# First chunk of a hybrid decoder step: mixing to the first two expert lists for 128 tokens alone, expert steps from the first list on, chunks written out

## The chip, the cores and the metric

The kernel runs on one core of one Trainium2 chip. The metric is device time in microseconds: the median of three runs before the change is 3288.98 us (3286.86 to 3291.66). Times inside an execution come from one profiled run of 3286.92 us, counted from the first instruction.

## The reference

The step takes 1024 prompt tokens (one sequence) and 8 sample tokens, each 1024 wide, all in float32. One layer:

```
h = rmsnorm(x);  u, xl, yl, ga, gb = split(h @ w_in)      # w_in 1024 x 3584
a = s5_branch(u)            # complex diagonal scan over time, GLU
b = rglru_branch(xl, yl)    # conv of width 4, gated scan over time
x = x + (sigmoid(ga) * (a @ w_proj_a) + sigmoid(gb) * (b @ w_proj_b)) @ w_out
x = x + peer(rmsnorm(x));   y = rmsnorm(x)
```

`peer` picks, for each token and each of 8 heads, 16 of 16384 experts: queries `q = xn @ w_q`, scores of two halves against 128 keys each, the best 16 of each half, the best 16 of their 256 sums, and a softmax over those. Then `sum_k softmax_k * gelu(u_k . xn) * v_k`, where u_k and v_k are rows of 1024 floats from two tables in memory. That is 128 rows of u and v for every token.

## The kernel before

**Tiling.** The prompt is worked in four chunks of C = 256 tokens (the last one with the 8 sample tokens). A chunk's *trunk* is everything from the first norm to the query scores, with channels on the partitions; then eight *lists* (one a head) are made on VectorE by `topk` (L1156), for two tiles of 128 tokens at once. A list gives 16 columns of expert numbers for each of the two tiles.

**Expert steps.** Each column of a tile is one *gather*: GpSimd's indirect DMA fetches one row of u and v (8 KB) for each of 128 tokens, 1 MB in all, into one of UV = 8 buffers of a ring (`gather`, L557). An expert *step* takes PAIR = 2 gathers: VectorE forms the dot products (`dots`, L1240), ScalarE the gelu and the weight, and a diagonal matrix of it (`weigh`, L610), TensorE multiplies the v row by that diagonal and sums in PSUM (`values`, L1493). For some steps VectorE adds one of the two v rows itself (`on_dve`, L134, and `row`, L1250), which spares TensorE that row. A chunk has BC = 128 steps, the first 64 for the first tile. GpSimd waits for the list (idx_ok) and for the buffer's last reader before each gather.

**Order.** Each engine runs the trunk of one chunk and the expert steps of the chunk before interleaved, by an order written out by hand: `upto(t)` issues expert steps up to place t of 128. The first OLD = 96 places run the last 96 steps of the chunk before beside the trunk (mixing at place 53, output 62, second norm 71, lists from 81 on, six places each); the last OWN = 32 run the chunk's own first steps beside its remaining lists. Chunk 0 has no chunk before it, so nothing is issued until place 96, which VectorE reaches in the third list. Chunks 1 and 2 are the two turns of a loop (`Fori`) on TensorE, VectorE, ScalarE and SyncE, with waits against counters kept in registers; on GpSimd the loop spans chunks 0 to 2. Because the chunk number is a register in the loop, it loads and norms 264 columns for the next chunk in both turns.

**Weights.** SyncE streams the trunk's weights, 72 tiles a chunk (28 of w_in, 4 of GLU, 8 mixing, 8 output, 16 query; the tiles are 512 KB, GLU's 256) through a ring of four slots; the tile for a slot is loaded when TensorE has finished the *unit* that used it (L451). Mixing (L1590) takes one tile of 128 output channels for all 256 tokens a unit, output (L1601) one tile of the contraction; a residual, a second norm and transposes (L1612) follow, then queries (`project`, L1425) and scores (L1630).

Of the kernel before, what the change touches and what calls it, by code (L numbers as in the profile page):

```python
# [48 lines left out]
OLD = BC - OWN  # L49
SLOT = 2 * HEADS * TOPK  # L50
# [7 lines left out]
EVACS = 56  # L58

# [62 lines left out]

def final_stage(c, s, prev):
# [7 lines left out]
    return c, 0, None  # L131


def on_dve(i):  # L134
# [7 lines left out]
def pe_slots(i):  # L142

    if i < 0:
        return pe_slots(SLOT + i) - pe_slots(SLOT)
    return sum(not on_dve(j) for j in range(i))


def dve_slots(i):

    return i - pe_slots(i)
# [7 lines left out]
def columns(c):  # L159

    return C if isinstance(c, int) and c < CH - 1 else N


def need(engine, semaphore, value):

    if not isinstance(value, int) or value > 0:
        engine.wait_ge(semaphore, value)


def interleaved(steps, done):  # L170

    def upto(t):
        while done[0] < t:
            next(steps)
            done[0] += 1
    return upto


def spread(batches, c, cp):

    if cp is not None:
        yield from batches(cp, OWN, BC, None)
    yield from batches(c, 0, OWN, cp)


def paced(batches, c, cp):

    return interleaved(spread(batches, c, cp), [OLD if cp is None else 0])

# [20 lines left out]
def build(nc, i_, o_):  # L210

    with ExitStack() as ctx:
# [117 lines left out]
        w8 = R.take(HEADS, NS)  # L330
        sS = xc.rearrange("p a b -> p (a b)")[:, 0:4 * NKEY].rearrange("p (a b) -> p a b", a=4)
# [59 lines left out]
        pool_at = sem("pool_at")  # L391
        dve_at = sem("dve_at")
        act_at = sem("act_at")
        sp_at = sem("sp_at")
# [48 lines left out]
        def _(sp):  # L443
            sp.dma_start(hT[:, :, 0:C], i_["xT"][:, :, 0:C]).then_inc(x_in, 16)
            weights = [i_["w_in"][m] for m in range(28)] + [i_["w_glu"][m] for m in range(4)] \
                + [i_["w_ab"][m] for m in range(8)] + [i_["w_out"][m] for m in range(8)] \
                + [i_["w_q"][m] for m in range(16)]

            def load_weights(l):
                width = weights[l].shape[1]  # L450
                sp.dma_start(ring[:, l % RING, 0:width], weights[l]).then_inc(slot_in[l % RING], 16)  # L451
# [6 lines left out]
            for l in range(RING):  # L458
                load_weights(l)
            sp.dma_start(bd, i_["lru_bd"]).then_inc(bd_in, 16)  # L460

            def wait(semaphore, value):
                sp.wait_ge(semaphore, value)
                sp.sem_inc(sp_at, 1)

            def load_x(c, last):

                wait(lru_ok, QT * (c + 1))
                if not (isinstance(c, int) and c == 0):
                    wait(y_out[0], 16 * c)  # L470
                sp.dma_start(acc[0], i_["x_tok"][bass.ds(c * C, P), :]).then_inc(tok_in, 16)
                sp.dma_start(x_tok[:, 0], i_["x_tok"][bass.ds(c * C + P, P), :]).then_inc(tok_in, 16)
                if last:
                    sp.dma_start(x_tok[0:NS, 1], i_["x_tok"][SEQ:TOK, :]).then_inc(tok_in, 16)

            def chunk(c, last):

                for l in range(RING, SLOTS):
                    if l == 52:
                        wait(x2_ok, 4 * (c + 1) + (2 if last else 0))  # L480
                        if last:
                            sp.dma_start(nfs, i_["norm_final"].partition_broadcast(P)).then_inc(nfs_in, 16)
                            wait(hn_ok, 2 * CH + 1)
                            sp.dma_start(hn_dram, hns[0:NS]).then_inc(hns_out, 16)
                        else:


                            n = columns(c + 1)
                            sp.dma_start(hT[:, :, 0:n], i_["xT"][:, :, bass.ds((c + 1) * C, n)]).then_inc(x_in, 16)
                    if l == 48:  # L490
                        sp.wait_ge(mix_ok, KT * (c + 1))
                        sp.dma_start(nffn, i_["norm_ffn"].partition_broadcast(P)).then_inc(nf_in, 16)
                    if l >= 48 and l % 2 == 0:
                        h = (l - 48) // 2
                        need(sp, s_mm, HEADS * c + h - 1)
                        sp.dma_start(kb[:, h % 2], i_["keys"][:, 2 * h:2 * h + 2, :]).then_inc(key_in[h % 2], 16)

                    sp.wait_ge(unit, UNITS * c + slot_unit(l - RING) + 1)
                    load_weights(l)
                    if l == 40:  # L500
                        load_x(c, last)
                if not last:
                    for l in range(RING):
                        sp.wait_ge(unit, UNITS * c + slot_unit(SLOTS - RING + l) + 1)
                        load_weights(l)

            chunk(0, False)
            with sp.Fori(0, CH - 2) as cp:
                chunk(cp + 1, False)
            chunk(CH - 1, True)  # L510
# [30 lines left out]
        def _(pool):  # L541
# [19 lines left out]
            def wait_free(c, i):  # L561

                if on_dve(i - UV):
                    pool.wait_ge(v_dve, dve_slots(SLOT) * c + dve_slots(i - UV) + 1)
                else:
                    pool.wait_ge(v_pe, pe_slots(SLOT) * c + pe_slots(i - UV) + 1 + UV)
                pool.sem_inc(pool_at, 1)

            def gathers(c, first, last):

                for i in range(first, last):
                    if i < SLOT // 2 and i % TOPK == 0:
                        pool.wait_ge(idx_ok, HEADS * c + i // TOPK + 1)
# [1151 lines left out]
```

## Time and profile before

| | |
|---|---|
| median of three runs | 3288.98 us |
| profiled execution | 3286.92 us, its span 3285.1 us |
| TensorE / VectorE / ScalarE / GpSimd busy | 2701.7 / 2500.6 / 966.8 / 1201.7 us |
| bytes moved by DMA | 1240.72 MB, of them 1082.20 MB gathered expert rows |
| mean granted TensorE clock | 0.929 |

Busy time is the time in which an engine has an instruction running. The DMA share is the mean busy share of the core's 16 DMA engines; a value of 1 means that more transfers only wait longer. A row of the timeline reads: start, duration, engine, line, operation, what it writes and reads, count, and in brackets how long the engine had been idle and what ended that. A float32 matmul stands as two instructions.

### The profile page before, as it was taken

What the parts mean: (1) busy time and instruction counts of PE and PEld (TensorE: products, weight loads), DVE (VectorE), ACT (ScalarE), POOL (GpSimd) and SP (SyncE); (2) the same over time, 40 slices, a digit from 0 to 9 for tenths busy, and PEclk for the clock granted to TensorE, in tenths of its full rate; (3) what the DMA queues carried; (4) which work ended last, traced back from release to release, by engine and by line L of the source; (5) the groups of instructions that cost most, each with busy time, mean ns of one, the idle gap of its engine ahead of it and who ended that gap; (6) DMA issues with size and microseconds to landing.
All of it is one profiled execution on the core that took longest, in us unless ns stands there. A gap on an engine that the chain in (4) does not pass through costs nothing.

```text
span 3285.1 us, 34164 instructions
## 1 busy us (share of the span) xinstructions
PE 2701.7 (82%) x8888; PEld 1525.6 (46%) x8888; DVE 2500.6 (76%) x5840; ACT 966.8 (29%) x2980; POOL 1201.7 (37%) x1048
## 2 busy tenths in 40 slices
PE   7996988888878888898868989889889996666566
PEld 6764545555334445555435445556534452222122
DVE  6827888887678887887668888888677887666764
ACT  2102332322134432322124432232123433222223
POOL 0001443344344443344343334333344433444443
PEclk9998999999999999999999999999999998777789
DMA  4255999999999999999999999999999998999998
GB/s 135 84 157 191 411 420 417 369 420 418 418 413 386 419 415 379 393 404 419 418 417 384 420 419 393 420 386 392 393 404 406 419 407 333 421 407 422 422 421 339
DMA packets 205500, 1240.72 MB, mean 378 GB/s; under 512 B 27608, under 2 KB 36184, under 8 KB 73200
## 3 DMA queue, kind: packets, MB, share of 16 engines
q0 software_dynamic: 148608, 1082.20, 80.3%
q1 hardware_dynamic: 54176, 147.73, 12.2%
q10 hardware_dynamic: 2512, 8.52, 0.7%
q8 instruction: 73, 1.20, 0.1%
q14 instruction: 131, 1.07, 0.1%
HBM read 1233.81 MB, written 4.55 MB: 377 GB/s over the span
## 4 chain that ended last, share of the span: by engine, by line
DMA 40%; PE 23%; DVE 21%; issue 7%; ACT 3%; DVEq 3%; POOL 2%; ACTq 1%; POOLq 0%
DMA arena<-in_uv,arena 40%; PE psum L1504 11%; DVE arena L1247 9%; PE psum L1425 7%; DVE arena L852 4%; DVE arena L844 3%; ACT arena L599 2%; PE psum L1601 2%; POOL arena L558 2%; DVE arena L1093 1%; PE psum L1590 1%; DVE arena L1134 1%; PE psum L1438 1%; PE psum L1411 1%; PE psum L1458 0%
## 5 line engine op out<-in xcount | busy, mean ns | idle before, releaser
L1504 PE MATMUL psum<-arena 128*128 128x512 f32 x3152 | 1600.9, 652 | 511.0 <-ACT arena L599 470.2
L558 POOL DMA_INDIRECT arena<-in_uv,arena x1032 | 1197.7, 1161 | 2056.0 <-PE psum L1504 1260.2
L1247 DVE CUSTOM_DVE_ANT_0 arena<-arena 128x1024 f32<-128x1024 f32 x1024 | 1236.5, 1223 | 519.9 <-DMA arena<-in_uv,arena 481.2
L1504 PEld LDWEIGHTS psum<-arena 128*128 128x128 f32 x3152 | 615.1, 204 | 1356.2 <-ACT arena L599 682.4
L599 ACT ACTIVATE arena<-arena 128x1 f32<-128x1 f32 (+4 forms) x2471 | 696.2, 313 | 1763.8 <-DVE arena L1247 1543.0
L1425 PE MATMUL psum<-arena 128*128 128x256 f32 (+1 forms) x2944 | 681.0, 386 | 17.5 <-DVE arena L852 6.2
L1425 PEld LDWEIGHTS psum<-arena 128*128 128x128 f32 x2944 | 564.1, 193 | 159.9 <-issue 69.3
L852 DVE SCALAR_TENSOR_TENSOR arena<-arena 128x1024 f32<-128x1024 f32 (+5 forms) x479 | 404.1, 851 | 79.5 <-ACT arena L599 38.7
L844 DVE TENSOR_TENSOR arena<-arena 128x256 f32<-128x256 f32 (+9 forms) x831 | 284.3, 382 | 23.3 <-issue 1.2
L599 ACT ACTIVATE arena<-psum 128x256 f32<-128x256 f32 (+6 forms) x261 | 106.2, 418 | 502.9 <-PE psum L1425 486.3
L599 ACT ACT_TABLE_LOAD x108 | 138.6, 1283 | 3.8 <-PEq L1707 0.8
L1601 PE MATMUL psum<-arena 128*128 128x512 f32 (+1 forms) x288 | 128.8, 593 | 1.4 <-DVE arena L852 1.4
L1590 PE MATMUL psum<-arena 128*128 128x256 f32 (+1 forms) x512 | 117.7, 386 | 1.1 <-DVE arena L852 1.1
L1590 PEld LDWEIGHTS psum<-arena 128*128 128x128 f32 x512 | 98.9, 194 | 27.3 <-issue 13.0
L1601 PEld LDWEIGHTS psum<-arena 128*128 128x128 f32 (+1 forms) x288 | 51.4, 181 | 75.8 <-issue 75.8
L1247 DVE DVE_READ_ACCUMULATOR2_ANT arena<- 128x1 f32 x1024 | 83.5, 82 | 3.7 <-issue 3.7
L1093 DVE TENSOR_TENSOR_SCAN arena<-arena 128x64 f32<-128x64 f32 x256 | 68.9, 331 | 3.0
L844 DVE TENSOR_TENSOR arena<-psum,arena 128x512 f32<-128x512 f32 (+1 forms) x73 | 52.1, 749 | 17.7 <-PE psum L1438 10.4
L1438 PEld LDWEIGHTS psum<-arena 32*128 32x128 f32 x512 | 50.1, 191 | 23.6 <-issue 21.6
L1438 PE MATMUL psum<-arena 32*128 32x128 f32 x512 | 56.2, 288 | 1.6 <-DVE arena L844 1.6
L1458 PE MATMUL psum<-arena 128*32 128x128 f32 x512 | 51.5, 279 | 5.3 <-DVEq L1122 5.3
L1458 PEld LDWEIGHTS psum<-arena 128*32 128x32 f32 x512 | 40.3, 111 | 14.6 <-issue 6.7
(88 smaller groups left out, 851.9 us busy)
## 6 DMA issues: line engine op xcount, KB each, us to landing
arena<-in_w_in SPq DMA_DIRECT2D x112, 512.0 KB, 7.9
arena<-in_w_q SPq DMA_DIRECT2D x64, 512.0 KB, 11.0
arena<-in_uv,arena POOLq DMA_INDIRECT x1032, 12.4
arena<-in_w_ab SPq DMA_DIRECT2D x32, 512.0 KB, 8.5
arena<-in_w_out SPq DMA_DIRECT2D x32, 512.0 KB, 7.9
arena<-in_w_glu SPq DMA_DIRECT2D x16, 256.0 KB, 7.2
arena<-in_x_tok SPq DMA_DIRECT2D x8, 512.0 KB
arena<-in_keys SPq DMA_DIRECT2D x32, 128.0 KB, 7.4
```

The source lines that it names most:

```text
L558: pool.indirect_dma_start(uvring[:, r], None, i_["uv"], bass.IndirectOffsetOnAxis(column, 0)).then_inc(uv_in[r], 16)
L599: return nc.scalar.activation(out, in_, f, **kw)
L844: return V.tensor_tensor(out, a, b, op)
L852: return V.scalar_tensor_tensor(out=out, in0=a, scalar=s1, in1=b, op0=op0, op1=op1)
L1093: V.tensor_tensor_scan(v, mag2[:, j:j + 1].to_broadcast([P, SEG]), v, start, ALU.mult, ALU.add)
L1247: V.tensor_tensor_reduce(out=u, in0=u, in1=hn[i // (SLOT // 2)], scale=1.0, scalar=0.0, op0=ALU.mult, op1=ALU.add, accum_out=dots_[:, b % ...
L1425: ins = mm(PB[u % 2][:, 0:n], w[:, P * t:P * t + P], rhs[:, t, 0:n], start=(t == 0), stop=(t == k - 1))
L1438: ins = mm(SB[j % 2][:, 2 * SEG * part:2 * SEG * part + 2 * SEG], wT[o:o + 32, QT * (2 * r + part) + q], uS[o:o + 32, q, 2 * SEG * r:2 * S ...
L1458: ins = mm(YB[q % 2][o:o + 32, 2 * SEG * r:2 * SEG * r + 2 * SEG], cT[:, 2 * r + part, j], hb[jp % 2][:, part, jj, 0:2 * SEG], start=False ...
L1504: ins = mm(PV[:, half], dg[:, PAIR * (b % 2) + k], uvring[:, i % UV, at:at + 512], start=(i % (SLOT // 2) == 0), stop=(pe_slots(i + 1) == ...
L1590: ins = mm(MIXB[m % 2][side][:, 0:n], w[:, 512 * side + P * t:512 * side + P * t + P], src[:, t, 0:n], start=(t == 0), stop=(t == QT - 1))
L1601: ins = mm(OUTB[t][half][0:rn], hT[:, k, r0:r0 + rn], w[:, 512 * half:512 * half + 512], start=(k == 0), stop=(k == KT - 1))
```

## The change

Chunk 0 ends differently (`first_lists` on TensorE, VectorE and ScalarE, `first_chunk` on SyncE):

- Mixing, output, residual, second norm, transposes, queries of heads 0 and 1 and their scores are done for its first 128 tokens alone. The lists of these two heads are made for that tile; the other 128 tokens' mixing runs between, and their output, norm and transposes after.
- The weights of mixing and output are loaded a second time for the other 128 tokens, and the first four query tiles again at the end, where the two heads' lists for the second tile are made as a ninth list. The tiles of chunk 0 become 84. The second norm's weights and the first two heads' keys have a copy of their own, loaded into the last two buffers of the gather ring.
- Gathers start with the first list; expert steps start inside the second one. Chunk 0 has 48 own steps, not 32, and so chunk 1's trunk runs beside 80 steps of chunk 0, not 96 (`steps_at`). `on_dve` gives VectorE 49 rows in chunk 0 (before: 59).
- The loops are gone: each engine's program has the four chunks one after the other, waits are against constants, and the norm of chunk 2 has 256 columns. The counters that each wait raised (pool_at, dve_at, act_at, sp_at) are gone.

`norm_row` waits for all 16 mixing units. In the diff, the name after @@ is the engine.

```diff
+OWN0 = 48
+U_MIX0, U_OUT0, U_MIX1, U_Q0, U_OUT1, U_Q1, UNITS0 = 40, 48, (56, 57, 58, 59, 62, 63, 66, 67), (60, 64), 68, 76, 92
+def at0_q(h):
+    return OLD + 6 * (h - 1)
...
 def on_dve(i):
-    step = i // PAIR % BC
-    if step < 32 or step >= 108:
+    c, step = divmod(i // PAIR, BC)
+    first, whole, last = (32, 82, 108) if c else (48, 90, 111)
+    if i < 0 or step < first or step >= last:
         return False
-    return i % 2 == 1 and (step >= 82 or step % 3 != 2)
+    return i % 2 == 1 and (step >= whole or step % 3 != 2)
...
+def steps_at(c, t):
+    old = BC - own(c - 1) if c else OLD
+    return t * old // OLD if t <= OLD else old + t - OLD
...
+            weights0 = trunk + mix + out + mix[0:4] + query[0:2] + mix[4:6] + query[2:4] + mix[6:8] + out \
+                + query[4:16] + query[0:4]
@@ SyncE @@
+            def first_chunk():
+                for l in range(RING, SLOTS0):
+                    if l == 28:
+                        sp.dma_start(nffn0, i_["norm_ffn"].partition_broadcast(P)).then_inc(nf0_in, 16)
+                        sp.dma_start(kb0, i_["keys"][:, 0:4, :]).then_inc(key0_in, 16)
+                    if l == 64:
+                        norm_row(0)
+                        keys(2, 0)
+                        keys(3, 0)
+                    if l == 72:
+                        next_columns(0)
...
+                    slot_free(0, l)
+                    load_weights(0, l)
+                    if l == 40:
+                        load_x(0, False)
...
             def gathers(c, first, last):
...
+                    if c == 0 and i == UV - 2:
+                        pool.wait_ge(s_mm, 2)
@@ VectorE @@
+            def first_lists(upto):
+                for m in range(KT):
+                    mix(m, U_MIX0 + m, early, MIXB[m % 2])
...
+                residual(0, P)
+                mean(0, 0)
+                scale(0, 0, nffn0, nf0_in)
+                for m in range(5):
+                    mix(m, U_MIX1[m], late, MIXB[m % 2])
+                dve.wait_ge(s_ev, 1)
+                for piece, _ in enumerate(topk(0, P, 1, lambda t: gn[:, 0], lambda t: idxn[:, 0])):
+                    if piece < 3:
+                        m = piece + 5
+                        mix(m, U_MIX1[m], late, MIXB[m % 2])
+                dve.sem_inc(idx_ok, 1)
+                dve.wait_ge(s_ev, 2)
+                for piece, _ in enumerate(topk(1, P, 1, lambda t: gn[:, 1], lambda t: idxn[:, 1])):
+                    if piece == 1:
+                        upto(OLD + 1)
+                        dve.wait_ge(unit, U_OUT1 + KT)
+                        residual(1, P)
+                    elif piece == 3:
+                        upto(OLD + 2)
+                        mean(1, 1)
+                dve.sem_inc(idx_ok, 1)
+                upto(OLD + 3)
+                scale(1, 1, nffn, nf_in)
+                for h in range(2, HEADS + 1):
+                    upto(at0_q(h))
@@ TensorE @@
+            def first_lists(upto):
...
+                for k in range(KT):
+                    out(0, U_OUT0 - 8 + k, k, [(0, P, 0)])
+                for m in range(3):
+                    mix1(m)
+                pe.wait_ge(hn_ok, 1)
+                transposes(0, P, lambda k: psum[:, k // 4, P * (k % 4):P * (k % 4) + P]).then_inc(tr_ok, 1)
+                mix1(3)
+                pe.wait_ge(tr_ev, 1)
...
+                for h in range(2):
+                    for s in range(2):
+                        query(U_Q0[h] + s, s, early, U_MIX0 + 2 * h)
+                    mix1(4 + 2 * h)
+                    if h:
+                        mix1(7)
...
+                    if h == 0:
+                        mix1(5)
+                pe.wait_ge(mix_ok, 2 * KT)
+                for k in range(KT):
+                    out(0, U_OUT1 - 8 + k, k, [(1, P, P)])
+                upto(OLD + 3)
+                pe.wait_ge(hn_ok, 2)
+                transposes(1, P, lambda k: psum[:, 4 + k // 4, P * (k % 4):P * (k % 4) + P]).then_inc(tr_ok, 1)
...
-            chunk(0, None, False)
-            with pe.Fori(0, CH - 2) as cp:
-                chunk(cp + 1, cp, False)
-            chunk(CH - 1, CH - 2, True)
+            for c in range(CH):
+                chunk(c, c == CH - 1)
```

## Rows read from the trace of the kernel before

**Rows 1.** The page: span, and busy time of each engine

```profile
span 3285.1 us, 34164 instructions
PE 2701.7 (82%) x8888; PEld 1525.6 (46%) x8888; DVE 2500.6 (76%) x5840; ACT 966.8 (29%) x2980; POOL 1201.7 (37%) x1048
```

**Rows 2.** The page: 40 equal slices, granted clock in tenths, DMA rate

```profile
PEclk9998999999999999999999999999999998777789
GB/s 135 84 157 191 411 420 417 369 420 418 418 413 386 419 415 379 393 404 419 418 417 384 420 419 393 420 386 392 393 404 406 419 407 333 421 407 422 422 421 339
```

**Rows 3.** Windows by stage: busy us of each engine, clock, DMA

```profile
core 0: us, PE busy (x) PEld busy (x) DVE busy (x) ACT busy (x) POOL busy (x), PEclk, DMA share, GB/s
0.00:186.00 186.00, 158.94 (x1040) 133.63 (x1040) 132.64 (x387) 38.26 (x74) 4.00 (x16) 0.94 0.34 106
186.00:345.00 159.00, 122.33 (x459) 84.86 (x460) 89.09 (x321) 31.30 (x72) 16.93 (x17) 0.90 0.60 209
345.00:486.00 141.00, 120.72 (x352) 63.10 (x351) 125.76 (x398) 57.47 (x173) 61.71 (x53) 1.00 1.01 418
486.00:770.00 284.00, 250.97 (x965) 159.85 (x964) 237.44 (x457) 79.71 (x259) 111.93 (x95) 0.96 0.99 404
770.00:970.00 200.00, 156.75 (x459) 84.29 (x458) 132.14 (x209) 47.56 (x155) 81.59 (x67) 0.93 1.01 416
970.00:1060.00 90.00, 80.40 (x243) 45.06 (x242) 78.05 (x245) 34.67 (x99) 34.91 (x30) 0.98 0.96 390
1232.00:1262.00 30.00, 23.22 (x80) 13.64 (x79) 16.47 (x33) 7.72 (x26) 5.75 (x6) 0.94 0.87 332
```

**Rows 4.** Timeline of GpSimd: the first, the eighth and the ninth gather

```profile
284.23 1.09 POOL L558 DMA_INDIRECT arena<-in_uv,arena  x1 [279.62 <-issue]
...
293.08 0.94 POOL L558 DMA_INDIRECT arena<-in_uv,arena  x1 [0.30 <-issue]
322.34 1.09 POOL L558 DMA_INDIRECT arena<-in_uv,arena  x1 [28.32 <-PE psum L1504]
```

**Rows 5.** Groups by line, 186 to 246 us, TensorE: mixing, output

```profile
L1590 PE MATMUL psum<-arena 128*128 128x256 f32 x128 | 27.9, 380 | 1.1 <-DVE arena L852 1.1
L1601 PE MATMUL psum<-arena 128*128 128x512 f32 x64 | 27.7, 594 | 1.4 <-DVE arena L852 1.4
```

**Rows 6.** Timeline, 243 to 268 us: residual, transposes, scores, first list

```profile
243.64 2.48 DVE L852 SCALAR_TENSOR_TENSOR arena<-psum,arena 128x512 f32<-128x512 f32 x4 [27.89 <-PE psum L1601]
...
251.82 3.67 PE L1612 MATMUL psum<-arena 128*128 128x128 f32 x16 [8.22 <-DVE arena L852]
...
265.19 1.16 PE L1630 MATMUL psum<-arena 128*128 128x128 f32 x8 [0.47 <-ACT arena L599]
...
267.15 0.87 DVE L1166 MAX8 arena<-arena 128x8 f32<-128x128 f32 x4 [15.39 <-ACTq L808]
```

**Rows 7.** DMA issues by line, 100 to 255 us: size, us to landing

```profile
arena<-in_w_out SPq DMA_DIRECT2D x8, 512.0 KB, 3.6
```

**Rows 8.** Timeline of VectorE: last instruction of the first list

```profile
282.89 0.17 DVE L852 SCALAR_TENSOR_TENSOR arena<-arena 128x16 uint32<-128x16 f32 x1
```

**Rows 9.** Groups by line and shape, 486 to 770 us: an expert step's work

```profile
L1247 DVE CUSTOM_DVE_ANT_0 arena<-arena 128x1024 f32<-128x1024 f32 x97 | 116.2, 1224 | 27.8 <-DMA arena<-in_uv,arena 22.1 <-issue 4.1
L852 DVE SCALAR_TENSOR_TENSOR arena<-arena 128x1024 f32<-128x1024 f32 x32 | 41.1, 1285 | 11.4 <-ACT arena L599 6.4 <-issue 5.0
...
L1504 PE MATMUL psum<-arena 128*128 128x512 f32 x261 | 130.4, 637 | 32.9 <-ACT arena L599 28.5 <-ACT psum L599 4.3
```

**Rows 10.** Timeline of VectorE: chunk 1's start, and the loop's turn

```profile
485.86 1.23 DVE L1247 CUSTOM_DVE_ANT_0 arena<-arena 128x1024 f32<-128x1024 f32 x1 [0.34 <-issue]
...
1244.45 1.23 DVE L1247 CUSTOM_DVE_ANT_0 arena<-arena 128x1024 f32<-128x1024 f32 x1 [5.91 <-issue]
```

**Rows 11.** Timeline of TensorE: sums of squares in chunk 0, chunk 1

```profile
280.62 3.72 PE L1411 MATMUL psum<-arena 128*128 128x256 f32 x16 [2.27 <-ACT arena L599]
...
1007.05 5.51 PE L1411 MATMUL psum<-arena 128*128 128x264 f32 x16 [2.33 <-ACT arena L599]
```

More of the change, by code:

```diff
@@ L131, in final_stage, with own, end, units @@
     return c, 0, None
+def own(c):
+    return OWN if c else OWN0
+def end(c):
+    return OLD + own(c)
+def units(c):
+    return UNITS0 + UNITS * (c - 1) if c else 0
+def evacs(c):
+    return EVACS0 + EVACS * (c - 1) if c else 0
+def slots(c):
+    return SLOTS0 + SLOTS * (c - 1) if c else 0
+def lists(c):
+    return HEADS * c + 1 if c else 0
+def mixes(c):
+    return KT * (c + 1) if c else 0
 def on_dve(i):
-    step = i // PAIR % BC
-    if step < 32 or step >= 108:
-        return False
-    return i % 2 == 1 and (step >= 82 or step % 3 != 2)
[L142 to L151, printed above, removed]
+    c, step = divmod(i // PAIR, BC)
+    first, whole, last = (32, 82, 108) if c else (48, 90, 111)
+    if i < 0 or step < first or step >= last:
+        return False
+    return i % 2 == 1 and (step >= whole or step % 3 != 2)
+PE_ROWS = [sum(not on_dve(j) for j in range(i)) for i in range(SLOT * CH + 1)]
+def pe_slots(c, i):
+    return PE_ROWS[max(SLOT * c + i, 0)]
+def dve_slots(c, i):
+    return max(SLOT * c + i, 0) - pe_slots(c, i)
 def slot_unit(l):
@@ L444, in _, with load_weights, slot_free @@
             sp.dma_start(hT[:, :, 0:C], i_["xT"][:, :, 0:C]).then_inc(x_in, 16)
[L445 to L451, printed above, removed]
+            trunk = [i_["w_in"][m] for m in range(28)] + [i_["w_glu"][m] for m in range(4)]
+            mix, out, query = [[i_[name][m] for m in range(n)] for name, n in (("w_ab", 8), ("w_out", 8), ("w_q", 16))]
+            weights0 = trunk + mix + out + mix[0:4] + query[0:2] + mix[4:6] + query[2:4] + mix[6:8] + out \
+                + query[4:16] + query[0:4]
+            weights = trunk + mix + out + query
+            def load_weights(c, l):
+                g = slots(c) + l
+                w = weights[l] if c else weights0[l]
+                sp.dma_start(ring[:, g % RING, 0:w.shape[1]], w).then_inc(slot_in[g % RING], 16)
+            def slot_free(c, l):
+                if l < RING:
+                    before, at = c - 1, (SLOTS if c > 1 else SLOTS0) - RING + l
+                else:
+                    before, at = c, l - RING
+                sp.wait_ge(unit, units(before) + slot_unit(at) + 1)
             for name, dst in (("lam_re", lre), ("lam_im", lim), ("prm", prm), ("nmix", nmix), ("b_raw", braw),
@@ L493, in chunk @@
                     if l >= 48 and l % 2 == 0:
                         h = (l - 48) // 2
[L495 to L499, printed above, removed]
+                        keys(h, lists(c) + h - 1)
+                    slot_free(c, l)
+                    load_weights(c, l)
@@ L500, in chunk @@
                     if l == 40:
                         load_x(c, last)
[L502 to L510, printed above, removed]
+            first_chunk()
+            for c in range(1, CH):
+                chunk(c, c == CH - 1)
@@ L693, in chunk @@
+            def chunk(c, last):
                 n = N if last else C
-                first = cp is None
-                upto = paced(batches, c, cp)
+                first = c == 0
+                upto = paced(batches, c)
                 y_done = [0]
@@ L1305, in chunk @@
+            def chunk(c, last):
                 n = N if last else C
-                first = cp is None
-                upto = paced(batches, c, cp)
+                first = c == 0
+                upto = paced(batches, c)
                 if last:
@@ L1525, in sample, with transposes, mix @@
                     ins.then_inc(vs_pe, 1)
-            def chunk(c, cp, last):
+            def transposes(t, rn, dst):
+                for k in range(KT):
+                    ins = nc.tensor.transpose(dst(k), hn_at[t][0:rn, P * k:P * k + P], ident[0:rn, 0:rn])
+                return ins
+            def mix(c, l, m, cols):
+                w = slot(c, l)
+                n = cols.stop - cols.start
+                for side, src in ((1, gy), (0, uS)):
+                    for t in range(QT):
+                        ins = mm(MIXB[m % 2][side][:, 0:n], w[:, 512 * side + P * t:512 * side + P * t + P],
+                                 src[:, t, cols], start=(t == 0), stop=(t == QT - 1))
+                ins.then_inc(unit, 1)
@@ L1528, in chunk @@
+            def chunk(c, last):
                 n = N if last else C
-                upto = paced(batches, c, cp)
-                first = cp is None
+                upto = paced(batches, c)
+                first = c == 0
                 steps = s5_steps(c, n, first)
@@ L1586, in chunk @@
                     if m >= 2:
[L1587 to L1592 removed]
+                        pe.wait_ge(mix_ok, mixes(c) + m - 1)
+                    mix(c, 32 + m, m, slice(0, n))
                 for k in range(KT):
                     upto(at_out(k))
[L1595 removed]
                     if k == 0:
[L1597 to L1603 removed]
+                        pe.wait_ge(evac, evacs(c) + U_MIX)
+                        pe.wait_ge(mix_ok, mixes(c + 1))
+                    out(c, 40 + k, k, rows_of(last))
                 upto(AT_TR)
```

409 lines of the change are left out of this document (283 added, 126 removed).

## The prediction

> **What bounds the kernel now.** I read the page's busy shares first. No engine is full: TensorE 82%, VectorE 76% [rows 1]. The slice rows say why. From slice 5 on the core moves some 420 GB/s in nearly every slice; only the first four are far below [rows 2]. The stage rows agree: 106 GB/s up to 186 us, 209 up to 345, then 418 with a DMA share of 1.01 [rows 3]. So from 345 us the DMA engines end each step: two gathers of 128 rows x 8 KB are 2.10 MB, or 5.0 us at 418 GB/s. An edit can gain by three things alone: bytes moved before 345 us, bytes not moved, or less idle DMA afterwards.
>
> Why is the start empty? The first gather leaves at 284.23, the eighth at 293.08, and the ring of eight rows is then full. The ninth waits 28.32 us for a free row [rows 4], because VectorE goes on with lists to the third before the first expert step. Ahead of 284 lies one chain on the first chunk's 256 tokens.
>
> **The change part by part: the first gather.** I go along the new chain from 187 us, where mixing starts.
> - Mixing for 128 tokens: 128 matmul instructions, as before, with half the columns. The 256-column ones took 27.9 us, 0.22 each; eight 128-column ones took 1.16 us, 0.145 each [rows 5, 6]. I take 0.145: 18.6 us, and 1 us for VectorE's last part.
> - Output: 32 instructions of 128x512 instead of 64, so 13.9 of 27.7 us [rows 5]. A weight tile is then used 1.7 us; the ring of four turns a slot in (3.6 + 1.7)/4 = 1.3 us with 3.6 from issue to landing [rows 7], so TensorE sets the pace.
> - Residual to transposes took 8.2 us for two tiles (243.64 to 251.82). One tile saves half of 2.48 twice and one square: 5 us.
> - Transposes to the list took 15.3 us (251.82 to 267.15) [rows 6]. Now: half the transposes and copies, 32 query instructions of 0.145, scores, and late mixing units of 2.3 us queued between them, of which the third waits until VectorE leaves the norm. About 16 us.
> - A list for two tiles took 15.9 us (267.15 to 283.06) [rows 6, 8]. One tile takes about 9. Three late mixes of 0.9 sit in it, and the second waits some 5 us for its unit, which stands behind the second list's query. About 16.5 us.
>
> Sum: 187 + 18.6 + 1 + 13.9 + 5 + 16 + 16.5 = 258, 26 us earlier than 284. Bounds: 250 if no late mix delays the chain; 278 if the 256 narrow instructions on it run at the wide pace of 0.22.
>
> **Bytes.** Added: mixing weights 4.19 MB, output weights 4.19, four query tiles 2.10, a norm row 0.52, two lists' keys 0.26: 11.3 MB. Each is one more SP issue; the two put ahead of the GLU weights lie under 106 GB/s and cost nothing. By 258 us I count 19.7 MB (106 x 186) plus 32 tiles and 1.8 MB of rows and keys, less what came early: 38 MB. If the DMA is full from 260 on, 345 us has 38 + 85 x 0.418 = 73.5 MB. Before it was 19.7 + 0.209 x 159 = 52.9 [rows 3]. The lead is 20.6 MB less the 11.3 added, 9.3 MB or **22 us**. It moves one for one with the first gather: 30 to 2 us.
>
> **Is it full from 260?** New waits stand there. SP holds the last four output tiles, the keys and the later query tiles back until all sixteen mixes are done, about 253; they land amid gathers, so VectorE's residual for the second tile, with the rest of the second list behind it, waits to about 269. POOL's seventh gather waits for the second scores, ready by then: nothing. TensorE waits for the second tile's norm to about 284 with expert rows queued behind it, and POOL waits for those. But values of the first two steps go ahead of that wait, so twelve gathers and some 4 MB of weights, 16.6 MB or 40 us, are out by then. I take no loss, and price one in a rival. Lists stay ahead: list k (from 2) is ready after step 6k-1, first gathered for after step 8k-4. VectorE's load per step stays that of 345 to 486, 126 of 141 us at 418 GB/s.
>
> **Chunk 1's trunk over 80 steps instead of 96.** This is what the earlier steps cost. Each moved step takes 5.0 us of DMA time out of the trunk, but only 3.3 us of VectorE (116.2 + 41.1 us over 48 steps) and 2.7 of TensorE (130.4 / 48) [rows 9]. From 486 to 770 the trunk had 48 steps, with TensorE at 251 and VectorE at 237 of 284 us [rows 3]. With 40 steps: DMA (0.404 x 284 - 8 x 2.10)/0.418 = 234 us, VectorE 211, TensorE 229. Three resources within 10%, on in-order engines, with a ring four steps deep. Lower bound of the loss: 0. Upper: VectorE paces all 16 steps, 16 x (5.0 - 3.3) = 27 us. The nearest row is 970 to 1060, TensorE and VectorE at 87 to 89%, where the rate was 390, not 418, 7% off. I take 5% of 234, **12 us** lost. The next 27 steps have VectorE at 66% (132 of 200) and lose nothing.
> Ten fewer rows go to VectorE in chunk 0 (49, not 59), 13 us off it, and as many matmul pairs onto TensorE; I leave that within the 12.
>
> **Chunks written out.** Where chunk 0 ran into the loop VectorE lost 0.34 us; at the loop's turn 5.91 us, waiting for nothing the profile shows [rows 10], and DMA fell to 332 GB/s for 30 us [rows 3]: 30 x (1 - 332/418) = 6.2 us. The loop also loads and sums 264 columns for chunk 2, where 256 do: 5.51 against 3.72 us of TensorE [rows 11]. Bounds 0 (DMA is idle there for another cause) and 16 us (turn, exit, two sums). I take the turn alone, **6 us**. The dropped counters beside waits I cost at nothing, under the full DMA; without that cover, a fraction of a microsecond a step.
> The Trainium skill ("Runtime: NRT & Kernel Launch", Instruction fetch mechanics) says a taken branch out of the prefetch window stalls the engine until the target is fetched. The trace agrees, 5.91 us against 0.34. By that rule the exit, a branch not taken, gives nothing back, which is the sum I made.
>
> **Sum.** -22 + 12 - 6 = -16 us. The profiled execution took 3286.9 us, a span of 3285.1 and 1.8 around it; that gives 3270.9. The median of the runs, 3289.0, lies 2.1 above it, so I forecast 3273.
>
> **Rivals.**
> 1. *The trunk fits for nothing.* DMA stays full in chunk 1, and loop and 264 columns give all 16 us: 3289 - 22 - 16 = 3251. For: busy counts include stretched matmuls, 0.50 us of wall (130.4/261) against 0.43 back to back (27.7/64). Against: TensorE at 229 of 234.
> 2. *The ring starves again.* TensorE's wait for the second norm keeps rows back, as the old start's 28.32 us did. If that costs 17 us, the lead is 5: 3289 - 5 + 12 - 6 = 3290. For: in-order TensorE, late output tiles. Against: the 40 us that are out.
> 3. *First gather at 278.* The narrow instructions run no faster. Lead 2: 3293. Against: 1.16 us for eight.
> 4. *Slower: TensorE's clock in chunk 1's trunk.* The granted clock there is 0.96 and 0.93 [rows 3]. If waits between short bursts bring it to 0.83, TensorE's 229 + 140 us grow by 13%, 48 us, of which 5 are slack and replace my 12: 3273 - 12 + 43 = 3304. It decides from about 0.87 down. For: the page's last slices hold 7 and 8 tenths [rows 2]. Against: fuller stretches hold 0.96 to 1.00.
> The Trainium skill ("TensorE: Matmul & The Clock Gate", HAM oscillation) says that short bursts with idle gaps lose the clock. The trace agrees at the start: 0.90 from 186 to 345.
>
> **How the numbers follow.** Forecast 0.55, rivals 0.18, 0.10, 0.09, 0.08. About 0.2%, 6.6 us, is what a measurement can tell from no change: faster is below 3282.4, slower above 3295.6. Faster: most of the forecast (0.48), rival 1, a little of 2 and 3: 0.72. Same: the rest of these, 0.18. Slower: rival 4 and a bit of 3: 0.10. The range, 3247 to 3298, leaves out a third of rival 1 below and rival 4 with a tail above.
>
> **What would show it.** First gather 250 to 262, POOL idle under 10 us between gathers up to the sixteenth, and 400 GB/s or more from 262 to 345: right on the lead. The stretch that ends at 1060 in rows 3 ends with chunk 1's first own expert step; after, that comes near 1060 - 22 + 12 = 1050, and the other 6 us only at the next chunk's start. If chunk 1's trunk runs at 395 to 405 GB/s, the 12 us were right; at 418, rival 1; with TensorE over 95% and the rate below 385, worse than I think. No idle gap of VectorE over 2 us at a chunk's start shows the loop's part. Wrong altogether: a first gather after 280.

## The result and the profile after

The changed kernel takes 3248.05 us, the median of four runs (3242.68 to 3249.83), beside 3287.92 us for the kernel before in the same session (3283.81 to 3291.66): a ratio of 0.9872, with a 95% interval of 0.986 to 0.9884. That is 40 us less, where 16 were forecast. The time lies at the low end of the range. Measured a second time, in another session, it took 3244.95 us, ratio 0.9877 (0.9863 to 0.9891).

The page of the changed kernel: span, busy time, granted clock and DMA rate by slice (a slice is 81 us).

```profile
span 3247.7 us, 31396 instructions
...
PE 2714.0 (84%) x9120; PEld 1542.8 (48%) x9120; DVE 2493.6 (77%) x5858; ACT 976.4 (30%) x3001; POOL 1225.6 (38%) x1048
...
PEclk9999999999989999999989999998999997878789
...
GB/s 136 95 212 396 403 419 420 409 396 419 418 417 385 411 420 419 381 420 419 418 418 400 418 417 403 387 416 374 417 401 418 420 395 298 421 407 421 422 422 332
```

Beside [rows 1, 2]: the engines' busy times hardly changed (the largest change is 24 us, GpSimd's), and there are fewer instructions (31396, not 34164) although TensorE has 232 more. What changed is the start: the DMA is near its full rate from slice 4 on (396 GB/s; before, slices 3 and 4 read 157 and 191).

The windows of the changed kernel, by stage (columns as in [rows 3]):

```profile
0.00:186.00 186.00, 160.05 (x1042) 134.44 (x1043) 133.24 (x388) 38.32 (x74) 4.01 (x16) 0.94 0.35 111
186.00:251.00 65.00, 59.17 (x381) 47.59 (x381) 23.18 (x90) 8.30 (x15) 0.00 (x0) 0.97 0.79 266
251.00:345.00 94.00, 81.86 (x229) 43.65 (x228) 63.93 (x195) 32.30 (x92) 34.20 (x33) 0.91 1.01 410
345.00:449.00 104.00, 95.07 (x293) 54.26 (x293) 93.75 (x294) 43.25 (x124) 42.27 (x38) 0.98 1.00 407
...
536.00:770.00 234.00, 220.18 (x909) 147.45 (x908) 203.39 (x401) 69.08 (x219) 92.88 (x76) 0.98 1.00 407
...
940.00:1030.00 90.00, 79.40 (x242) 45.83 (x242) 76.70 (x250) 34.93 (x99) 32.73 (x29) 0.96 0.95 389
1195.00:1225.00 30.00, 27.92 (x95) 16.61 (x94) 22.95 (x51) 10.03 (x31) 10.96 (x10) 0.94 1.01 418
```

The one window from 186 to 345 us in [rows 3], 209 GB/s, is shown here as two: 266 GB/s without a gather, then 410 with a DMA share of 1.01. The bytes moved by 345 us are the sum of the first three windows (111 x 186 + 266 x 65 + 410 x 94, in kilobytes), 76.5 MB; the same sum of [rows 3] is 52.9. In exchange the whole run moves 11.0 MB more (1251.68 against 1240.72). The last two windows answer to the last two of [rows 3]: chunk 1's first own expert step comes at 1030, not at 1060, and at the place of the loop's turn the rate is 418 instead of 332.

The new chain to the first gather, first on TensorE (186 to 237 us) ...

```profile
185.75 9.17 PE L1775 MATMUL psum<-arena 128*128 128x128 f32 x80 [1.07 <-issue]
...
201.94 1.95 PE L1784 MATMUL psum<-arena 128*128 128x512 f32 x4 [0.99 <-issue]
204.38 12.28 PE L1784 MATMUL psum<-arena 128*128 128x512 f32 x28 [0.48 <-DMA arena<-in_w_out]
...
225.59 1.91 PE L1766 MATMUL psum<-arena 128*128 128x128 f32 x8
...
229.35 3.74 PE L1796 MATMUL psum<-arena 128*128 128x128 f32 x32
```

... then on VectorE: the residual, the list's start, the late mix that it waits longest for, and the list's end ...

```profile
216.70 1.29 DVE L1015 SCALAR_TENSOR_TENSOR arena<-psum,arena 128x512 f32<-128x512 f32 x2 [14.86 <-PE psum L1784]
...
235.80 0.49 DVE L1329 MAX8 arena<-arena 128x8 f32<-128x128 f32 x2
...
242.51 0.49 DVE L1015 SCALAR_TENSOR_TENSOR arena<-arena,psum 128x128 f32<-128x128 f32 x2 [3.59 <-PE psum L1775]
...
250.64 0.17 DVE L1015 SCALAR_TENSOR_TENSOR arena<-arena 128x16 uint32<-128x16 f32 x1
```

... and on GpSimd: the first, eighth, ninth, twelfth and thirteenth gather.

```profile
251.13 1.09 POOL L651 DMA_INDIRECT arena<-in_uv,arena  x1 [246.53 <-DVEq L1383]
...
260.00 1.52 POOL L651 DMA_INDIRECT arena<-in_uv,arena  x1 [0.30 <-issue]
270.21 0.94 POOL L651 DMA_INDIRECT arena<-in_uv,arena  x1 [8.70 <-PE psum L1740]
...
277.58 0.94 POOL L651 DMA_INDIRECT arena<-in_uv,arena  x1 [0.78 <-PE psum L1740]
289.97 0.94 POOL L651 DMA_INDIRECT arena<-in_uv,arena  x1 [11.45 <-PE psum L1740]
```

The first gather leaves at 251, not 284, and the ninth waits 8.70 us where [rows 4] had 28.32. Twelve gathers are out before TensorE's wait for the second norm holds the thirteenth back by 11.45 us, and the rate from 251 to 345, 410 GB/s, shows that this hole is nearly covered.

In chunk 1's trunk (groups by line and shape, 536 to 770 us) the expert work runs at VectorE's price an instruction of [rows 9], and at a slightly lower one on TensorE (617 ns, before 637):

```profile
L1410 DVE CUSTOM_DVE_ANT_0 arena<-arena 128x1024 f32<-128x1024 f32 x76 | 91.0, 1223 | 16.6 <-DMA arena<-in_uv,arena 12.7 <-issue 1.9
L1015 DVE SCALAR_TENSOR_TENSOR arena<-arena 128x1024 f32<-128x1024 f32 x26 | 33.4, 1285 | 6.6 <-ACT arena L692 4.3
...
L1740 PE MATMUL psum<-arena 128*128 128x512 f32 x208 | 100.0, 617 | 13.0 <-ACT arena L692 9.8 <-ACT psum L692 3.3
```

At the place where the loop turned, VectorE waited 5.91 us in [rows 10]; here, 0.16:

```profile
1207.23 1.23 DVE L1410 CUSTOM_DVE_ANT_0 arena<-arena 128x1024 f32<-128x1024 f32 x1 [0.16 <-issue]
```

### The profile page after: what moved, and what is told of

Read it like the earlier page. It is cut to its first block, busy times and chain, and to the rows that moved or that the text cites. A ratio compares the mean times of both kernels' runs of the same rounds, so it can differ in the third digit from the quotient of the medians.

```text
span 3247.7 us, 31396 instructions
## 1 busy us (share of the span) xinstructions
PE 2714.0 (84%) x9120; PEld 1542.8 (48%) x9120; DVE 2493.6 (77%) x5858; ACT 976.4 (30%) x3001; POOL 1225.6 (38%) x1048
## 2 busy tenths in 40 slices
DMA packets 208636, 1251.68 MB, mean 385 GB/s; under 512 B 27961, under 2 KB 36537, under 8 KB 76369
## 4 chain that ended last, share of the span: by engine, by line
DMA 41%; PE 26%; DVE 21%; issue 3%; ACT 3%; DVEq 2%; POOL 2%; ACTq 1%; POOLq 0%
DMA arena<-in_uv,arena 40%; PE psum L1740 13%; DVE arena L1410 10%; PE psum L1661 6%; DVE arena L1015 4%; DVE arena L1007 3%; ACT arena L692 2%; POOL arena L651 2%; PE psum L1784 2%; PE psum L1796 1%; DVE arena L1256 1%; PE psum L1775 1%; PE psum L1674 1%; PE psum L1694 1%; PE psum L1646 1%
## 5 line engine op out<-in xcount | busy, mean ns | idle before, releaser
L651 POOL DMA_INDIRECT arena<-in_uv,arena x1032 | 1221.6, 1184 | 1994.7 <-PE psum L1740 1381.0
L1740 PEld LDWEIGHTS psum<-arena 128*128 128x128 f32 x3192 | 620.2, 202 | 1303.6 <-ACT arena L692 642.1
L692 ACT ACTIVATE arena<-arena 128x128 f32<-128x128 f32 (+3 forms) x2481 | 699.0, 313 | 1633.7 <-DVE arena L1410 1478.4
L1661 PE MATMUL psum<-arena 128*128 128x256 f32 (+1 forms) x2688 | 622.5, 387 | 12.0 <-DVE arena L1015 6.4
L1661 PEld LDWEIGHTS psum<-arena 128*128 128x128 f32 x2688 | 515.4, 193 | 143.5 <-issue 71.3
L1015 DVE SCALAR_TENSOR_TENSOR arena<-arena 128x1024 f32<-128x1024 f32 (+6 forms) x477 | 392.7, 830 | 66.8 <-ACT arena L692 35.9
L1007 DVE TENSOR_TENSOR arena<-arena 128x256 f32<-128x256 f32 (+10 forms) x832 | 285.0, 382 | 24.1 <-issue 1.7
L692 ACT ACTIVATE arena<-psum 128x256 f32<-128x256 f32 (+7 forms) x266 | 107.3, 414 | 554.5 <-PE psum L1661 481.4
L1775 PE MATMUL psum<-arena 128*128 128x128 f32 (+2 forms) x640 | 123.7, 350 | 7.2 <-DVE arena L1015 5.7
L1775 PEld LDWEIGHTS psum<-arena 128*128 128x128 f32 x640 | 106.8, 199 | 31.8 <-issue 12.8
L1796 PE MATMUL psum<-arena 128*128 128x256 f32 (+1 forms) x320 | 60.3, 343 | 1.1 <-ACTq L811 1.1
L1796 PEld LDWEIGHTS psum<-arena 128*128 128x128 f32 x320 | 52.6, 194 | 13.4 <-issue 7.2
```

The source lines that it names most:

```text
L651: pool.indirect_dma_start(uvring[:, r], None, i_["uv"], bass.IndirectOffsetOnAxis(column, 0)).then_inc(uv_in[r], 16)
L692: return nc.scalar.activation(out, in_, f, **kw)
L1007: return V.tensor_tensor(out, a, b, op)
L1015: return V.scalar_tensor_tensor(out=out, in0=a, scalar=s1, in1=b, op0=op0, op1=op1)
L1661: ins = mm(PB[u % 2][:, 0:n], w[:, P * t:P * t + P], rhs[:, t, 0:n], start=(t == 0), stop=(t == k - 1))
L1740: ins = mm(PV[:, half], dg[:, PAIR * (b % 2) + k], uvring[:, i % UV, at:at + 512], start=(i % (SLOT // 2) == 0), stop=(pe_slots(c, i + 1) ...
```

## The experiments

The forecast had three terms: the start, the trunk, the loops. Three runs take the program's form alone (loops, columns, counters), and two put one counter back into the changed kernel. Four take parts of the start and the trunk, and two come back to what was left. Ratios are to the kernel before, measured beside each on the same chip.

### The loops written out, nothing else

The kernel before, with its five loops unrolled, first with 264 columns kept for chunk 2, then with 256.

```diff
-            with dve.Fori(0, CH - 2) as cp:      # and on the other four engines
+            for cp in range(CH - 2):
...
-    return C if isinstance(c, int) and c < CH - 1 else N
+    return C if c < 2 else N                     # first run only: chunk 2 keeps 264
```

> The kernel before with its loops written out as four chunks; chunk 2 keeps the 264 columns that the loop gave it. Theory A (the written-out chunks gave about 17 us of the 40: 13 at the loop's turn and 4 at its exit): 13 to 17 us below before, near 3273, with VectorE idle under 1 us where it lost 5.91 us at the turn. Theory B (6 us, as predicted, and the rest of the 40 came from the start): near 3282.

> As the last one, with 256 columns for chunk 2's norm. Theory A: 1 to 4 us below it, because one sum of squares falls from 5.5 to 3.7 us of TensorE and a full ring hides part of that; the two together 15 to 18 below before, near 3271. Theory B: the columns change nothing that can be measured, near 3281.

Measured: 3281.41 us, ratio 0.9989 (0.998 to 0.9998), and 3280.71 us, ratio 0.9986 (0.9978 to 0.9995). The loops are worth 4 us, with the interval of the second from 2 to 7; eight columns fewer in chunk 2 are worth nothing that can be measured. Theory B holds for both. The window of the second at the place of the loop's turn shows that the dip of 332 GB/s in [rows 3] was the loop's; the difference, 89 GB/s over 30 us, is 2.7 MB or 6 us, within the interval:

```profile
1232.00:1262.00 30.00, 29.26 (x114) 18.55 (x113) 22.40 (x50) 9.23 (x31) 10.32 (x10) 0.97 1.02 421
```

### The counters left out

The last kernel (256 columns, loops unrolled), and the four counters gone: seven lines like these.

```diff
                 pool.wait_ge(v_pe, ...)
-                pool.sem_inc(pool_at, 1)
...
                     dve.wait_ge(s_ev, HEADS * c + h + 1)
-                    dve.sem_inc(dve_at, 1)
```

> The kernel before with loops written out (256 columns) and without the counters that waits raised on POOL, SP, ScalarE and VectorE. Theory A (these counters are what chunks 2 and 3 lose 8 us by, next to the changed kernel): near 3273, 8 us below the written-out kernel's 3281. Theory B (they cost nothing under a full DMA; the 8 us belong to something else or to chance): 3279 to 3282.

Measured: 3272.09 us, ratio 0.9962 (0.9948 to 0.9977), against 0.9986 with them; the intervals do not overlap, if barely, and the two were measured in different sessions. Lines that compute nothing cost some 8 us. GpSimd's waits, by what ended them (us in total, times, longest), first with the counters (256 columns, loops unrolled) ...

```profile
POOL arena L558 <- PE psum L1504: 1227.6, 495, 28.7
POOL arena L558 <- issue: 475.9, 394, 280.1
```

... then without:

```profile
POOL arena L553 <- PE psum L1493: 1338.4, 640, 28.1
...
POOL arena L553 <- DVEq L1210: 277.5, 1, 277.5
POOL arena L553 <- issue: 89.5, 237, 4.7
```

With counters, 394 waits seem to end for no reason in the profile: the counter stood between the reason and the gather. Without them all but 237 have a releaser, and the first wait is put down to VectorE's list. How much of the 8 us falls in the start, where no full DMA covers it, is not settled: from 186 to 345 us the kernel without counters moved 212 GB/s and the unrolled one with them 201, but the kernel before, which has them too, 209 [rows 3].

### GpSimd's counter put back into the changed kernel, once and twice

```diff
                     pool.wait_ge(v_pe, pe_slots(c, i - UV) + 1)
+                pool.sem_inc(pool_at, 1)          # second run: twice
```

> The changed kernel with GpSimd's counter put back: one semaphore increment behind each of GpSimd's waits, as the kernel before had it (about one for each gather, two where a list is also waited for). Theory: the increments are what the dropped counters cost, an instruction of its own between a freed row buffer and the next gather. Then the whole 0.0024 of the ratio (8 us) comes back: ratio 0.9896 to 0.990, some 3255 us, and the first gather leaves 0.8 to 1.1 us behind the list's end instead of 0.3. Rival A: only the other engines' counters cost, or the difference came from the compiled layout of the program: ratio 0.987 to 0.988, as the changed kernel. Rival B: with the start filled, the increments hide under a full DMA: under 3 us, 0.9875 to 0.988.

> The same with two increments behind each of GpSimd's waits. Theory: the cost follows the number of increments, so twice the loss, some 16 us: ratio 0.992, 3262 us; list's end to first gather about 1.5 to 1.9 us. Rival B (hidden under a full DMA until it doesn't fit): still 0.988. If one increment costs all and the second nothing (the instruction's cost overlaps with the gather's own issue): 0.990, as with one.

Measured: 3252.49 us, ratio 0.9895 (0.988 to 0.991), and 3252.75 us, ratio 0.99 (0.9887 to 0.9914). In the same session the changed kernel with four rows moved (below) took 3245.13; the unchanged file has the ratios 0.9872 and 0.9877 from two other sessions. Each of these intervals overlaps with that of one counter, but all nine runs with counters lie at 3249.78 us or above, and all eight of the unchanged file at 3249.83 or below. So GpSimd's counter alone brings back 6 to 8 us, most of what the four cost, and a second one nothing that can be measured: the theory that each increment has its price was wrong. That the two runs agree also speaks against a mere accident of the compiled program. The list's last instruction and the first gather show what one does. With the counter put back there are two increments ahead of this gather, one for the list's wait and one for the buffer's. The list's end on VectorE, and the gather:

```profile
250.81 0.17 DVE L1020 SCALAR_TENSOR_TENSOR arena<-arena 128x16 uint32<-128x16 f32 x1
```
```profile
252.04 1.09 POOL L652 DMA_INDIRECT arena<-in_uv,arena  x1 [247.45 <-issue]
```

With the counter doubled, four increments; again the list's end and the gather:

```profile
247.56 0.17 DVE L1024 SCALAR_TENSOR_TENSOR arena<-arena 128x16 uint32<-128x16 f32 x1
```
```profile
248.96 1.09 POOL L652 DMA_INDIRECT arena<-in_uv,arena  x1 [244.36 <-issue]
```

From the list's end the gather leaves 0.32 us later in the changed kernel (250.81 to 251.13), 1.06 with the counter, 1.23 with it doubled. Two increments cost 0.74, two more only 0.17, each read from one gather; the last section has the same over some 500. Gathers that find their buffer free pay nothing: the second to the eighth follow each other by 0.30 us of idle time in all three.

### The steps started early, on 256 tokens

The changed kernel without the split in two tiles and its second loads: lists for 256 tokens as before, steps from inside the second list, 40 own steps in chunk 0.

```diff
-OWN0 = 48
+OWN0 = 40
...
-                if first:
-                    first_lists(upto)
-                    return
```

> Chunks written out, and chunk 0's expert steps start inside its second list (40 own steps), but mixing, output, norm and lists stay on all 256 tokens and nothing is loaded twice. The first gather stays near 284. Theory A (filling the idle DMA is all that counts): from 286 to 345 us some 6 MB more are moved than before, worth 15 us, with the loops 17: near 3256, so the part for 128 tokens alone, with its 11.3 MB, adds only about 8 us. Rival (the early start for 128 tokens is the change, and steps alone stall on the ring as before): near 3268.

Measured: 3258.71 us, ratio 0.992 (0.9906 to 0.9934), 14 us below the kernel without loops and counters. Its window from 186 to 345 us:

```profile
186.00:345.00 159.00, 131.11 (x457) 85.05 (x456) 87.54 (x287) 39.45 (x93) 29.86 (x26) 0.92 0.65 249
```

249 GB/s against the 212 of the kernel without loops and counters are 5.9 MB, 14 us of a full DMA. Its first gather leaves at 281, hardly earlier than there (282), but its ninth waits 4.92 us and not 28.10; that the ring doesn't starve is worth half of what the start brings. The split into tiles, with eight own steps more, brings the other half, 0.992 to 0.9872, for its 11 MB. The time is close to the 3256 of Theory A partly by luck: its 17 us for the loops are 4 of loops and 8 of counters.

### The first gather held back

```diff
+                    if c == 0 and i == 0:
+                        pool.wait_ge(unit, U_OUT1 + KT)
```

> The changed kernel, where the first gather also waits for the last output unit of the second tile, so that it starts some 8 to 10 us later (about 260) while weights still land. Theory A (DMA idle before the first gather is lost for good, one for one): 5 to 9 us above the changed kernel, less what the output weights gain by having the DMA alone. Theory B (later slack takes it up, as the ring is full by 300 either way): within 2 us.

Measured: 3253.54 us, ratio 0.9898 (0.9884 to 0.9913); the unchanged kernel in the same session took 3244.95. The first gather left at 261.47, 10.3 us later, and the time is 8.6 us longer. Its window from 251 to 345 us has 374 GB/s, the changed kernel's 410: 3.4 MB less, or 8 us.

```profile
251.00:345.00 94.00, 73.14 (x215) 40.87 (x214) 56.99 (x170) 30.36 (x84) 34.14 (x30) 0.89 0.96 374
```

So Theory A holds: the lead goes by the bytes, nearly one for one with the first gather. The ratios, 0.9898 against 0.9877, give 7 us, and no run of one kernel reaches a run of the other.

### More steps moved out of chunk 1's trunk

Chunk 0 with 64 and with 56 own steps, so that the trunk runs beside 64 and 72, not 80.

```diff
-OWN0 = 48
+OWN0 = 64        # second run: 56
```

> The changed kernel with 64 own steps in chunk 0 instead of 48, so that chunk 1's trunk runs beside 64 steps. Theory A (the shorter cover costs nothing, since busy counts of TensorE hold waiting): within 4 us of 3248. Theory B (TensorE is at its bound there; 251 - 16 x 2.7 = 208 us of it against 194 of DMA in the first half of the trunk): 14 us or more above, 3262 to 3268, with the DMA rate in chunk 1's trunk below 390 GB/s.

> The changed kernel with 56 own steps in chunk 0, so 72 beside chunk 1's trunk; 64 of them cost 13 us against 80. Theory A (below some number of steps TensorE becomes the bound, and 80 is above it): 2 to 5 us above the changed kernel. Theory B (each step taken away costs the same): 6 to 7 us above.

Measured: 3256.28 us, ratio 0.9912 (0.99 to 0.9925), and 3252.48 us, ratio 0.9889 (0.9875 to 0.9903). With 64 own steps the trunk is squeezed too far: 8 us by the medians and 12 to 13 by the ratios above the changed kernel, between the two theories. With 56 it is 4 to 6 us by the ratios and 8 by the medians of the session (3252.48 against 3244.95), and the intervals overlap, so neither theory is decided. Part of the price shows in the trunk's last 90 us, with 64, then with 56 own steps:

```profile
940.00:1030.00 90.00, 80.06 (x258) 48.00 (x258) 65.54 (x197) 34.17 (x92) 29.28 (x26) 0.94 0.91 364
```
```profile
940.00:1030.00 90.00, 82.06 (x253) 47.79 (x252) 71.09 (x225) 33.44 (x96) 32.08 (x28) 0.94 0.92 365
```

364 and 365 GB/s against 389 and 381 in the two profiled runs of the changed kernel. From 536 to 770 us they have 399 and 401, against 407. The profiled run is the slowest of its kernel in both. The sixteen steps of the change itself cost less than the next sixteen: from 345 us to about chunk 1's first own step, the kernel without loops and counters, the changed kernel and its second measurement (next part) move 410, 409 and 407 GB/s:

```profile
345.00:1052.00 707.00, 608.51 (x2007) 351.52 (x2006) 570.96 (x1298) 219.43 (x685) 282.68 (x243) 0.96 1.00 410
```
```profile
345.00:1030.00 685.00, 610.14 (x2094) 365.83 (x2094) 566.58 (x1359) 219.82 (x672) 273.91 (x229) 0.96 1.00 409
```
```profile
345.00:1030.00 685.00, 602.36 (x2088) 359.46 (x2087) 564.78 (x1355) 218.91 (x672) 267.50 (x228) 0.98 1.00 407
```

Over 685 us that is a loss of 2 and of 5 us at 418 GB/s.

### The changed kernel again, and four rows more on VectorE

The second measurement of the unchanged file:

> The changed kernel again, on the chip of this call, so that the others of the call can be set against it. 0.986 to 0.988 of before; the profile may differ by 3 us in any chunk. If chunks 2 and 3 again take some 8 us less than in the kernel before with its loops written out, that is not chance.

Measured: 3244.95 us, ratio 0.9877, as told. Its profiled run has a span of 3238.5, 9 us less than the profile shown here, and nearly all of the 9 lie behind chunk 3's first step (2529.3 us in one, 2529.7 in the other). What causes that stays open; the readings here end before it. From chunk 1's first own step to chunk 3's first it takes 1498 us, the first measurement 1500 and the unrolled kernel with 256 columns 1510, so the difference was no chance; the kernel without counters, 1504, has more than half of it.

Then every second row on VectorE from chunk 0's step 78 on, not 90:

```diff
-    first, whole, last = (32, 82, 108) if c else (48, 90, 111)
+    first, whole, last = (32, 82, 108) if c else (48, 78, 111)
```

> The changed kernel with every second row on VectorE from chunk 0's step 78 on instead of step 90: four rows more (53 instead of 49) go from TensorE to VectorE inside chunk 1's trunk, where TensorE was busy 220 and VectorE 203 of 234 us. Four rows are some 8 us of matmul wall (130.4 us for 522 instructions, 8 a row pair and half) off TensorE and 4 x 1.28 = 5 us onto VectorE. Theory: what the trunk still loses (the DMA's idle time of 7 to 8 us between steps 64 and 128) is TensorE's order of work, so 2 to 5 us are gained: ratio 0.986, chunk 1's first own step at 1026 to 1028. Rival: both engines are within their slack there and the loss lies in the waits between them: 0.987 to 0.988, first own step at 1030 to 1032. Other side: VectorE is late with the trunk's own work, 1035 and more, 0.989.

Measured: 3245.13 us, ratio 0.9872 (0.9855 to 0.9889); chunk 1's first own step at 1029.5. Neither faster nor slower than the changed kernel: a gain of 2 to 5 us is neither shown nor excluded, and VectorE is not late.

## Why the prediction was wrong

The mechanism was right: bytes moved before 345 us, a somewhat dearer trunk, the loops. The direction was right, and 38 MB at the first gather, twelve gathers out and 11.3 MB more were found (37.9, twelve, 11.0). But 16 us were forecast and 40 measured. Three sizes were off to the same side, the lead, the trunk and the counters, and no one of them makes up the 24 us alone.

| term | forecast | measured | from |
|---|---|---|---|
| the start's lead | -22 us | -28 to -30 | 76.5 MB by 345 us, less 11.0 added, less 53.8 (the kernel without loops and counters) or 52.9 (before), at 418 GB/s; two start experiments agree with their bytes |
| chunk 1's trunk | +12 | +2 to +5 | 409 and 407 GB/s against 410 from 345 us on |
| loops | -6 | -4 (2 to 7) | unrolled alone |
| counters | 0 | -8 | left out; GpSimd's put back, 6 to 8 |

With a lead of 28 the measured terms come to 35 to 38 us. The ratio's interval spans 38 to 46, so a few us may lie elsewhere; where, no run shows.

**"The dropped counters beside waits I cost at nothing, under the full DMA."** This step failed: the term was put at nothing, and it was 8 us. I had the condition ("without that cover, a fraction of a microsecond a step") and took the cover for granted. A full DMA hides what lies beside it, but the gather's issue is what keeps it full: each of GpSimd's waits for a row buffer is followed by the gather that the buffer is for, and half a microsecond in between (0.80 less 0.26, last section) comes off the ring's lead. With the counter, 522 of the 1032 gathers really wait, so the delay adds up to some 280 us (an estimate, 522 x 0.54); all but 6 to 8 of it stayed hidden. The price and its half microsecond are measured; that it passes through the ring's lead is argued. The change had named the lines, and [rows 4] had the trace of them, a list that ends at 283.06 [rows 8] and a gather at 284.23.

**The lead.** The instant was too late: 251, not 258, and with it every byte (38 MB at 251, not at 258). The chain's main mis-sized term is the narrow matmul. I took 0.145 us from a group of eight; eighty take 9.17, 0.115 each, about half of the wide 0.22. The trace's groups of 32 and 80 (3.74 and 9.17 us) fit 0.12 us once and 0.113 an instruction, so a group of eight is too small to price one. Mixing took 16.2 us to the output's first matmul (185.75 to 201.94), not 19.6; transposes to the list took 10.2 (225.59 to 235.80), not 16; the list 15.0, not 16.5. One term went the other way: residual to transposes took 8.9 (216.70 to 225.59), not 5, since the transposes stand behind the third late mixing unit, which waits for VectorE. I had put that wait behind the transposes; the two terms together took 19.1, not 21. TensorE set the output's pace, as told, with 14.7 us for 13.9.

**The trunk.** This step failed too, by 7 to 10 us. "I take 5% of 234" was taken from the one window below the full rate, as if the trunk of before had run at 418. It had run at 404 [rows 3]; the shorter one runs at 407, with TensorE at 94% and VectorE at 87%. So its rate there lost nothing, and my own sign for it, "395 to 405 GB/s: the 12 us were right", read a level that was there before the change. The last 90 us were no full stretch before either: 390 GB/s, then 389 and 381. By bytes the trunk loses 2 to 5 us against the kernel without loops and counters. By chunk 1's first own step it is some 5 to 8: that kernel has it at 1052.5, less 28 would be 1024.5, and the changed kernel has it at 1030 and 1032. Clear of noise, the price of squeezing shows with 64 steps alone.

**The loops.** Right within the interval: the turn's dip is gone, and 264 columns count for nothing. The Trainium skill ("Runtime: NRT & Kernel Launch", Instruction fetch mechanics) says that a taken branch out of the prefetch window stalls and that kernels prefer full unrolling for this, among other reasons; the traces agree, 5.91 us of VectorE's idle time against 0.16.

**The rivals.** The first came nearest in time (3251) but for the wrong reason: the trunk is nearly free, yet loops and columns gave 4 of its 16 us. The ring did wait for the second norm, 11.45 us where my sign allowed 10, but at 410 GB/s. The first gather was not late, and the granted clock of the shorter trunk was 0.98 from 536 to 770 us, not 0.83.

## What to carry to other kernels

Where a transfer engine is full for most of a run, price a change of the start in bytes moved by a fixed instant, after the added ones: here 24 MB less 11 gave 28 to 30 us, and half of it came from not letting a ring run dry, which cost no byte. Compare a rate with that of the same stage before, not with the engine's best. And look at the queue that issues the transfers before saying that a full transfer engine hides an instruction: here one between a wait that really waits and its gather cost half a microsecond each time, of which the ring hid most and not all.

## What was not expected of the hardware

Increments of a semaphore between a wait that really waits and an indirect DMA delay it: two by 0.74 us, two more by 0.17. Where the wait is over beforehand they cost nothing. In the traces' records the wait is then an instruction of its own, 1032 more of them (31396 against 32428 in all), and the median gather behind one begins 0.76 us after it ends. Counted from the update of the semaphore that a gather waits for, over the gathers that really wait, the median is 0.26 us in the changed kernel (765 gathers), 0.80 with the counter (522) and 0.87 with it doubled (523). The changed kernel itself has 33 gathers that wait for two semaphores, one of them in an instruction ahead, without any increment; they begin 0.72 us after that instruction. So in these records a separate instruction costs as much without an increment as with one.

```profile
span 3248.0 us, 32428 instructions
```

The Trainium skill ("Perfetto Trace Analysis", DMA Instruction — SWDGE (GPSIMD)) says that such an instruction is decoded and pushed into a wait queue before its semaphores are satisfied. That would explain it: the gather that carries the wait itself would be ready when the buffer comes free, the one behind a counter would have to be brought in first. The runs show the delay and that it hardly grows with the number of counters; that decoding is what takes the time, none of them shows.
